# The first norm of the second block: context half made during the preceding down GEMM, latent half 256 columns wide

### What does this kernel compute?

```python
x = first_block(x, ...)                 # ends in a layer norm with ln_g, ln_b
xl, xc = x, ctx                         # second_block
...
hl = modulate_2(xl, norm_mix_g[0], sh1l, sc1l)   # RMS norm, then scale and shift
hc = modulate_2(xc, norm_mix_g[0], sh1c, sc1c)
yc, yl = even_mixer(hc, hl, even_w_in[0], ...)   # starts with hc @ w_in, hl @ w_in
```

### What was edited?

The context tokens are loaded while `out11` runs (behind its panel 5 instead of behind its last). ScalarE squares them behind the split of panel 5, TensorE sums them behind panel 5's products, and ScalarE and VectorE normalize and split the context half before the last accumulator is ready. The layer norm's last step (gain and bias) is applied by the squaring activation, and VectorE writes the same values beside it. Root, reciprocal and chunks run on the 256 latent columns alone. `evengate` gets a high buffer of its own, 128 columns wide; its high part (ScalarE) and low part (VectorE instead of GpSimd) and the high and low parts of the first `even` panel are made beside the chain. The `stage_end` between the blocks goes, and 14 dummy matmuls replace 42. Other norms only count their semaphores from another start; a few buffers move.

```diff
-        kept_hi = {"evengate": region(E_T, KD, PANEL, of=arena_r), "up0": region(UC + 4096, KD, PANEL, of=arena_r)}
-        kept_hi["even"] = kept_hi["evengate"]
-
-        def input_chunks(slot, consts, bias, mem, panels, root):
+        kept_hi = {"even": region(E_T, KD, PANEL, of=arena_r), "up0": region(UC + 4096, KD, PANEL, of=arena_r)}
+        kept_hi["evengate"] = region(E_T + 2048, KD, P, of=arena_r)
...
+                        if g.name == "out11" and i == 5:
+                            sp.wait_ge(S("cond_done"), CARRY["even"][0])
+                            sp.dma_start(X[:, :, 0:T], xs[:, :, 0:T]).then_inc(S("context_loaded"), 16)
...
                     if i in (3, 5, 7):
                         mean_pair(g, (i - 3) // 2)
+                    if i == 5 and g.name == "out11":
+                        for k in range(KD):
+                            pe.wait_ge(S("rms_sq"), k + 1)
+                            mm = pe.matmul(mix[:, 2, 0:T], ones_d[:, :], H[:, k, lat], start=(k == 0), stop=(k == KD - 1))
+                        mm.then_inc(S("rms_ready"), 1)
...
-                busy((42, 42, 42, 13, 0)[n])
+                busy((14, 42, 42, 13, 0)[n])
...
-                    if l == DEPTH - 1 and f == 1:
-                        stage_end(pe, count)
...
-                rms_norm(rms, both)
+                rms_norm(rms, both if l == 1 else lat)
...
-            low(G["evengate"], 0, 0)
-            for name in ("even", "up0"):
-                groups(pool, G[name], lambda it, u, g=G[name]: low(g, it, u))
+            pool.wait_ge(S("low_made"), split_count(G["even"], 0, 0, 1))
+            for u in range(1, G["even"].n):
+                low(G["even"], 0, u)
+            groups(pool, G["up0"], lambda it, u: low(G["up0"], it, u))
...
-                else:
-                    for k in range(KD):
-                        act.wait_ge(S("scaled"), n * KD + k + 1)
-                        c = (3 * l + j) * KD + k
-                        act.eng.activation(X[:, k, lat], X[:, k, lat], ACT.Identity, scale=col("ln_g", c), bias=col("ln_b", c))
-                act.drain().then_inc(S("x_ready"), 1)
+                    act.drain().then_inc(S("x_ready"), 1)
+
+            def context_squares():
+
+                act.wait_ge(S("context_loaded"), 48)
+                for k in range(KD):
+                    act.activation(H[:, k, lat], X[:, k, ctx_tok], ACT.Square).then_inc(S("rms_sq"), 1)
+
+            def context_norm(gain, shift):
+
+                act.activation(rms_cols[:, 16:17], eps_ln, ACT.Sqrt)
+                act.wait_ge(S("rms_ready"), 1)
+                act.activation(std[:, lat], mix[:, 2, 0:T], ACT.Sqrt, bias=eps_rms).then_inc(S("rms_std"), 1)
+                for k in range(0, KD, 2):
+                    act.wait_ge(S("rms_scaled"), k + 2)
+                    for i in (k, k + 1):
+                        act.activation(in_raw[0][i][:, ctx_tok], H[:, i, ctx_tok], ACT.Identity, scale=gain(i, 1), bias=shift[:, i, 1:2])
+                        act.activation(H_r[:, i, ctx_tok], in_raw[0][i][:, ctx_tok], ACT.Copy).then_inc(S("rms_parts"), 1)
+
+            def first_rms_norm(n, gain, shift):
+
+                g = G["evengate"]
+                act.wait_ge(landed[g.p0 % SLOTS], 16 * (g.p0 // SLOTS + 1))
+                act.activation(kept_hi["evengate"], half_panel(g, 0, 0), ACT.Copy).then_inc(S("high_made"), 2)
+                for k in range(KD):
+                    act.wait_ge(S("scaled"), n * KD + k + 1)
+                    c = (3 * DEPTH - 1) * KD + k
+                    act.activation(squares[:, k, 0:T], X[:, k, lat], ACT.Square, scale=col("ln_g", c), bias=col("ln_b", c)).then_inc(S("rms_sq"), 1)
+                high_kept(G["even"], 0, 0, 0)
+                act.wait_ge(S("rms_ready"), 2)
+                act.activation(std[:, 0:T], mix[:, 0, 0:T], ACT.Sqrt, bias=eps_rms).then_inc(S("rms_std"), 1)
+                high_kept(G["even"], 0, 0, 1)
+                for k in range(KD):
+                    act.wait_ge(S("rms_scaled"), KD + k + 1)
+                    act.activation(in_raw[0][k][:, lat], H[:, k, lat], ACT.Identity, scale=gain(k, 0), bias=shift[:, k, 0:1])
+                    act.activation(H_r[:, k, lat], in_raw[0][k][:, lat], ACT.Copy).then_inc(S("rms_parts"), 1)
...
                     for i in range(2, 8):
                         high(out, 0, i)
+                        if out.name == "out11" and i == 5:
+                            context_squares()
+                    if out.name == "out11":
+                        context_norm(gain, shift)
                     layer_norm(n, l, 2 * f, G[f"out{l}{f}"])
                     n += 1
-                    if l == DEPTH - 1 and f == 1:
-                        stage_end(act, count)
-            rms = 0
+            first_rms_norm(n - 1, gain, shift)
+            rms = 1
...
-                    for j in range(2):
-                        high_kept(g, 0, 0, j)
...
+                    if g.name == "out11" and n == 3:
+                        context_norm()
                     b = wait_ready(dve, g, 0, n)
                     for j in range(2):
                         k = 2 * n + j
                         i = stt(X[:, k, lat], acc[b][:, j * T:j * T + T], mod1[:, gate0 + k:gate0 + k + 1], X[:, k, lat], ALU.mult, ALU.add)
                     i.then_inc(free[b], 1)
+
+            def context_norm():
+
+                gains(0, "norm_mix_g_2", 8)
+                dve.wait_ge(S("rms_std"), 1)
+                dve.reciprocal(std[:, lat], std[:, lat])
+                for k in range(0, KD + 2, 2):
+                    if k < KD:
+                        dve.tensor_tensor(H[:, k:k + 2, ctx_tok], X[:, k:k + 2, ctx_tok], bc(std[:, lat], 2), ALU.mult).then_inc(S("rms_scaled"), 2)
+                    if k >= 2:
+                        for i in (k - 2, k - 1):
+                            dve.wait_ge(S("rms_parts"), i + 1)
+                            dve.tensor_tensor(in_lo[0][i][:, ctx_tok], in_raw[0][i][:, ctx_tok], H_r[:, i, ctx_tok], ALU.subtract)
+
+            def gains(l, name, s0, streams=(0, 1)):
+
+                for v in streams:
+                    stt(gain2[:, :, v], mods2[:, l, s0:s0 + 8, v], 1.0, cols[:, COL[name] + 8 * l:COL[name] + 8 * l + 8], ALU.add, ALU.mult)
+                dve.drain()
+
+            def first_rms_norm():
+
+                c = COL["ln_g"] + (3 * DEPTH - 1) * KD, COL["ln_b"] + (3 * DEPTH - 1) * KD
+                for k in range(KD):
+                    dve.wait_ge(S("rms_sq"), KD + k + 1)
+                    dve.tensor_scalar(X[:, k, lat], X[:, k, lat], cols[:, c[0] + k:c[0] + k + 1], cols[:, c[1] + k:c[1] + k + 1], ALU.mult, ALU.add)
+                g = G["evengate"]
+                dve.wait_ge(S("high_made"), split_count(g, 0, 0, 1))
+                dve.tensor_tensor(half_panel(g, 0, 0, slots_r), half_panel(g, 0, 0), kept_hi["evengate"], ALU.subtract).then_inc(S("low_made"), 2)
+                dve.wait_ge(S("rms_std"), 2)
+                dve.reciprocal(std[:, 0:T], std[:, 0:T])
+                for k in range(KD + 2):
+                    if k < KD:
+                        dve.tensor_tensor(H[:, k, lat], X[:, k, lat], std[:, 0:T], ALU.mult).then_inc(S("rms_scaled"), 1)
+                    if k >= 2:
+                        dve.wait_ge(S("rms_parts"), KD + k - 1)
+                        dve.tensor_tensor(in_lo[0][k - 2][:, lat], in_raw[0][k - 2][:, lat], H_r[:, k - 2, lat], ALU.subtract).then_inc(S("rms_out"), 1)
+                low(G["even"], 0, 0)
...
-                        dve.wait_ge(S("x_ready"), n)
-                        stage_end(dve, count)
-            rms = 0
+            first_rms_norm()
+            rms = 1
             for l in range(DEPTH):
                 mod2 = mods2[:, l, :, :]
-
-                def gains(name, s0, streams=(0, 1)):
-                    for v in streams:
-                        stt(gain2[:, :, v], mod2[:, s0:s0 + 8, v], 1.0, cols[:, COL[name] + 8 * l:COL[name] + 8 * l + 8], ALU.add, ALU.mult)
-                    dve.drain()
-
-                gains("norm_mix_g_2", 8)
                 if l == 1:
+                    gains(1, "norm_mix_g_2", 8)
                     dve.memset(ones_g, 1.0 / 512)
-                rms_norm(rms, both)
-                rms += 1
+                    rms_norm(rms, both)
```

More of the change, by code:

```diff
@@ L251, in program @@
         biasC = sb("bias_causal", [P, 4, T])
+        poolw_r = sb_r("pool_blocks_r", [P, DEPTH, 2, P])
         poolw = sb("pool_blocks", [P, DEPTH, 2, P])
@@ L405, in program, with input_chunks @@
         squares2 = region(UC, KD, 2 * T)
-        kept_hi = {"evengate": region(E_T, KD, PANEL, of=arena_r), "up0": region(UC + 4096, KD, PANEL, of=arena_r)}
-        kept_hi["even"] = kept_hi["evengate"]
-        def input_chunks(slot, consts, bias, mem, panels, root):
+        kept_hi = {"even": region(E_T, KD, PANEL, of=arena_r), "up0": region(UC + 4096, KD, PANEL, of=arena_r)}
```

(51 more changed lines are left out.)

### What does the profiler show before the change?

One profiled execution on the slowest core, in us unless ns is written; L12 is line 12 of the kernel. 1 busy time (PEld: TensorE's weight loads), 2 busy tenths in 40 slices (PEclk: granted clock), 3 DMA queues, 4 the chain that ended last, 5 costly groups with the idle time before them and its releaser, 6 DMA issues.

```text
span 3071.1 us, 47677 instructions
## 1 busy us (share of the span) xinstructions
PE 2793.7 (91%) x18018; PEld 2354.5 (77%) x18018; DVE 1876.8 (61%) x3226; ACT 1029.5 (34%) x1331; POOL 197.3 (6%) x89
## 2 busy tenths in 40 slices
PE   3999998999999998999899567999999899969998
PEld 3998877899998887899778445587744767648887
DVE  6784254677785854657474665477732676762881
ACT  2432132443543124153454342333300644431211
POOL 0000000000000000000044000144300000000000
PEclk9999999999999998999999678999999999979999
DMA  8786634577673932456252101122244221103441
GB/s 302 277 321 239 220 107 152 202 260 280 222 274 132 344 136 83 165 179 241 88 197 78 64 1 62 55 96 96 98 172 162 79 73 56 69 14 126 154 171 71
DMA packets 107882, 469.60 MB, mean 153 GB/s; under 512 B 7020, under 2 KB 58808, under 8 KB 60088
## 3 DMA queue, kind: packets, MB, share of 16 engines
q1 hardware_dynamic: 107704, 467.19, 42.0%
HBM read 466.10 MB, written 1.06 MB: 152 GB/s over the span
## 4 chain that ended last, share of the span: by engine, by line
issue 52%; PE 31%; DVE 8%; DVEq 5%; ACT 2%; ACTq 1%; POOLq 0%
PE accs L795 9%; PE accs L683 4%; DVEq L2602 2%; PE accs L696 2%; PE accs L697 2%; PE accs L698 2%; DVE arena L2579 2%; PE accs L1144 2%; PE accs L1145 1%; PE accs L1146 1%; DVE normed L86 1%; ACT arena L76 1%; PE mix L1195 1%; PE mix L842 1%; DVE arena L86 1%
## 5 line engine op out<-in xcount | busy, mean ns | idle before, releaser
L696 PE MATMUL accs<-normed_r,arena_r 128*128 128x256 f32 (+2 forms) x1864 | 587.3, 315 | 19.3 <-DVEq L2028 6.6
L697 PE MATMUL accs<-arena_r 128*128 128x256 f32 (+1 forms) x2090 | 594.0, 284 | 0.0
L698 PE MATMUL accs<-normed_r,panel_r 128*128 128x256 f32 (+2 forms) x1872 | 586.4, 313 | 0.0
L683 PE MATMUL accs<-normed,panel 128*128 128x256 f32 x2176 | 483.6, 383 | 6.4 <-ACTq L474 3.0
L683 PEld LDWEIGHTS accs<-normed,panel 128*128 128x128 f32 x2176 | 414.0, 192 | 70.7 <-ACTq L474 4.3
L697 PEld LDWEIGHTS accs<-arena_r 128*128 128x128 f32 x2090 | 394.6, 189 | 2.2 <-issue 0.2
L696 PEld LDWEIGHTS accs<-normed_r,arena_r 128*128 128x128 f32 (+1 forms) x1864 | 351.9, 189 | 57.4 <-issue 14.8
L86 DVE TENSOR_TENSOR panel_r<-panel,arena_r 128x1024 fp32r<-128x1024 f32 (+1 forms) x240 | 319.7, 1332 | 124.1 <-ACTq L1391 85.1
L1390 ACT ACTIVATE arena_r<-panel 128x1024 fp32r<-128x1024 f32 (+1 forms) x240 | 275.3, 1147 | 321.9 <-PE accs L698 113.8
L698 PEld LDWEIGHTS accs<-normed_r,panel_r 128*128 128x128 f32 (+1 forms) x1872 | 351.7, 188 | 24.3
L2579 DVE SCALAR_TENSOR_TENSOR arena<-accs,vectors,arena 128x189 f32<-128x189 f32 (+2 forms) x704 | 279.2, 428 | 95.8 <-issue 63.0
(11 more groups left out here) (378 smaller groups left out, 4159.8 us busy)
## 6 DMA issues: line engine op xcount, KB each, us to landing
panel<-w SPq DMA_DIRECT2D x250, 1024.0 KB, 4.9
panel<-w SPq DMA_DIRECT2D x48, 1408.0 KB, 7.9
cond_panel<-wc SPq DMA_DIRECT2D x53, 1024.0 KB, 7.0
normed<-wc SPq DMA_DIRECT2D x45, 1024.0 KB, 7.5
arena<-wc SPq DMA_DIRECT2D x21, 1024.0 KB, 6.7
residual<-xs SPq DMA_DIRECT2D x2, 1024.0 KB, 11.1
residual<-wc SPq DMA_DIRECT2D x1, 1024.0 KB, 13.4
residual<-crows SPq DMA_DIRECT2D x2, 512.0 KB, 8.6
```

What stands on the lines that cost most here:

```text
L683: mm = pe.matmul(acc[b][:, o:o + ntok], w[:, k * PANEL + j * P:k * PANEL + j * P + P], rhs(k), start=(k == 0), stop=(k == KD - 1))
L696: pe.matmul(out, hi[:, k, 0:m], src_hi(k), start=clear and k == 0, stop=False, skip_group_check=True)
L697: pe.matmul(out, hi[:, k, 0:m], src_lo(k), start=False, stop=False, skip_group_check=True)
L698: mm = pe.matmul(out, lo[:, k, 0:m], src_hi(k), start=False, stop=last and k == n - 1, skip_group_check=True)
```

### What were the times without the change?

| what | value |
|---|---|
| time, median of 3 (lowest to highest) | 3074.62 us (3071.11 to 3078.48) |
| profiled execution | 3071.11 us, span 3071.1 us |
| PE busy | 2793.7 us (91%) |
| DVE busy | 1876.8 us (61%) |
| ACT busy | 1029.5 us (34%) |
| POOL busy | 197.3 us (6%) |
| TensorE from 1500 to 1510 us | busy 1.58 of 10 us, granted clock 0.74 |
| TensorE from 1530 to 1540 us | busy 7.76 of 10 us, granted clock 0.61 |
| TensorE from 1540 to 1550 us | busy 6.27 of 10 us, granted clock 0.67 |

### What was expected?

A chain hopping between ScalarE, VectorE and TensorE, not TensorE, was taken to bound the stretch. Its terms put the first feature panel at 1529 us against 1546.4, 17.4 us less; forecast 3057 us, range 3049 to 3066.

### Faster or slower?

Change in run time: -0.91%.

| | changed | before | ratio (95% interval) |
|---|---|---|---|
| first comparison, 4 runs each | 3046.0 us (3044.03 to 3052.08) | 3075.94 us (3071.11 to 3078.48) | 0.9909 (0.9895 to 0.9923) |
| second comparison, changed kernel run again, 4 runs | 3049.88 us (3048.25 to 3051.79) | 3072.7 us | 0.993 (0.9914 to 0.9947) |

Over all runs of this study the changed kernel's 8 have a median of 3048.6 us and the 35 of the kernel before 3072.7 us: 24.1 us less. One more run of the kernel before was a slow one, 3919.02 us at a granted clock of 0.684, and is left out. The profiled execution took 3044.03 us, span 3042.2 us; TensorE is busy for 2773.0 us (91%), VectorE 1886.8, ScalarE 1031.4, GpSimd 188.9 us.

A forecast was written before the change was run, and what follows sets the result against it.

The forecast's parts named there:

- The sum of the chain: Last down GEMM to first feature panel: that panel starts at 1529 us against 1546.4, 17.4 us less.
- the context sums: Eight sums added inside the last down GEMM, which TensorE bounds: taken as 3.5 us of added time.
- squares: In the chain, eight squares with drains, applying gain and bias themselves: 5.3 us, ending at 1513 us.
- chunks: In the chain, eight chunks of two 256-wide activations with drains: about 1.25 us each, ending at 1527 us.
- The context work: Between GEMM panels, fits barely: about 10 us of ScalarE from 1484 ends near 1495 us, the GEMM at 1497.
- the fear that it would hold up the panel splits: In the down GEMM, context squares and chunks delay splits; GEMM stalls some 25 us, 3082 us; chance of slower 0.03.
- The step that failed: Feature GEMM behind the chain: busy on TensorE, so it shifts whole with the 17.4 us gained ahead of it.

The follow-up runs named there:

- the first pair: Profiled traces of the changed kernel and the kernel before, from the first comparison: 3046.0 us changed, 3075.94 us before.
- a second pair: Traces of the kernel before and the changed kernel, each run once more unchanged: 3071.15 us before, 3049.88 us changed.

### Why was the prediction right in its sum and wrong in its time?

**The main cause.** The chain between the last down GEMM and the first feature product became shorter: from the layer norm's root to that product it takes 24.3 and 24.4 us in two traces of the changed kernel and 45.4 and 45.0 in two of the kernel before, and the GEMM pays 3.5 us for it between traces with the same clock ahead of the added sums (4.4 in the first pair, where it differed). With the context half alone put back into the chain the kernel took 9.9 us longer than the changed kernel on the same chip, with the panel splits alone put back 6.0 us longer. With the layer norm's write-back alone put back the trace shows 2.5 us more in the chain, but the four timed runs 7.0 us more. By the traces the three come to 8.3, 7.1 and 2.5 us, 17.9 of the 19.7 us that the stretch up to the end of the first feature panel has gained. The rest was not put back: the meeting of the engines, for which the trace of the kernel before leaves 0.5 us between the end of the write-back and the squares, and 28 of the 42 dummy matmuls that fill TensorE's wait behind the root (with 14 the kernel takes 3048.6 us, with none 3047.58).

**The sum of the chain was right.** Forecast were 17.4 us less at the first feature product; counted from a common mark ahead of the GEMM (the issue of a load) the traces show 16.7 us, and 17.1 in a second pair. The forecast had the GEMM end at 1497 us and the first feature product at 1529, 32 us later; the changed kernel shows 31.9 (1491.9 to 1523.83 us). Its terms hold too: the context sums were put at 3.5 us and took 3.62, squares at 5.3 and took 5.38, chunks at about 1.25 us each and came every 1.17. The context work did fit into the GEMM, and the fear that it would hold up the panel splits did not come true: the last context chunk was done at 1489.1 us, ahead of the GEMM's last accumulator.

**The step that failed.** The feature GEMM behind the chain "is busy on TensorE and shifts whole", said the prediction. It became shorter as well. Before, 14 of the 48 products of the first feature panel ran at half clock, 0.43 us apart (granted clock 0.50); changed, all ran at 1.00, 0.23 us apart, and the panel was 2.8 us shorter (14.1 against 11.3 us; 14.0 against 11.3 in the second pair). The prediction priced the waits of TensorE and not what they do to its clock.

Two things that the change took away share in this. One is the slow pace ahead of the panel: before, the small gate panel got a group of three products every 1.72 us and the clock fell to 0.51; changed, it gets one every 1.17 us and the clock stays at 1.00. The other is the wait for the panel's own split, 3.73 us before and 0.56 changed. With the slow pace alone put back (512-wide chunks) 3 of the 48 products ran at half clock and the panel was 0.6 us longer than changed; with the splits alone put back, at the quick pace, about 7 did and it was 1.6 us longer. The dummy matmuls are not the reason: without the 14 of them the clock was 0.50 at the start of the gate panel and 1.00 in the feature panel, and the kernel took 3047.58 us. The Trainium skill, "TensorE: Matmul & The Clock Gate", Part 1, says of the gate that "the default state is throttled, and activity releases the throttle"; the trace agrees, with 0.51 at the wider gaps between groups and 1.00 at the narrower ones. But the pace alone does not settle the clock: in a later up GEMM, where groups come every 1.72 us in all the traces, it stayed at 1.00 in six of eight.

**Then the base.** The first comparison's 29.9 us are larger than what the runs bear out: 8 runs of the changed kernel against 35 of the kernel before give 24.1 us. The common mark ahead of the GEMM, behind identical instructions, lies anywhere from 1403.6 to 1410.5 us in eight traces, and the profiled pair happened to be 5.9 us apart there. Of the 28.9 us between the spans of that pair 16.7 are the chain, 2.8 the clock of the feature panel, 5.9 this scatter and 3.5 lie behind the panel. The forecast range, 3049 to 3066 us, left 8 us below the forecast of 3057, and the last three come to 12; even the median of all 8 runs, 3048.6 us, is just outside it. That the sum of the chain was good to 1 us is the prediction's merit; that the first comparison missed the range by 3 us and not by less is in part chance.

**What stays open.** 24.1 us by the runs against 19.7 (the mean of two pairs of traces) by the stretch leave 4.4 us. About 1.4 of them lie in the first panel of the next up GEMM, 450 us on: in 6 us of it the clock was 0.50 in both traces of the kernel before and 1.00 in all six traces of the others. The windows of TensorE there, before and then changed:

```profile
1973.12:1979.12 6.00, 5.55 (x13) 3.70 (x13) 1.97 (x3) 2.87 (x5) 0.00 (x0) 0.50 0.00 0
```

```profile
1947.24:1953.24 6.00, 4.50 (x19) 3.15 (x18) 2.07 (x3) 3.84 (x7) 0.50 (x1) 1.00 0.00 0
```

Why the clock differs there, where the instructions are the same, was not tried. The rest cannot be told from scatter: from the end of the first feature panel to the end of the program two traces of before took 1510.6 and 1511.3 us, the changed kernel 1507.1 and 1507.9, and it without the dummies 1511.1. Open too is the layer norm's write-back: put back alone it costs 2.5 us in the chain of its trace and 7.0 in the time of its four runs.

### What carries over to other kernels?

Price a chain that hops between engines by its rows, and then look at the granted clock of the matmuls that come behind it: if the chain feeds TensorE in groups with gaps and then makes it wait for the next panel, removing both can also give that panel its clock back, here 2.8 us on top of 16.7. Work that is independent of the chain (another stream's half, a panel's split) may go into a GEMM that TensorE bounds, at the price of its own matmuls, here 3.62 us of them and 3.5 us of GEMM. Before a gain of less than one per cent is explained by the trace, measure how far a mark behind identical instructions moves between executions: here 7 us.

### What did the hardware show that was not expected?

GpSimd's subtraction holds VectorE. In the kernel before, one 512-wide multiplication of the chunks takes 2.68 us where the others take 0.69, while GpSimd splits the gate panel beside it; from the timelines of VectorE (narrow window) and GpSimd:

```profile
1524.27 2.68 DVE L86 TENSOR_TENSOR normed<-residual,std 128x512 f32<-128x512 f32 x1
...
1523.81 2.59 POOL L1351 TENSOR_TENSOR panel_r<-panel,arena_r 128x1024 fp32r<-128x1024 f32 x1 [0.18 <-issue]
...
1529.44 0.69 DVE L86 TENSOR_TENSOR normed<-residual,std 128x512 f32<-128x512 f32 x1
```

It shows again with the splits alone put back, 2.02 against 0.43 us for the first 256-column chunk, and not in the changed kernel, where VectorE makes that split itself in 1.23 us ahead of the reciprocal. The Trainium skill, "GPSIMD Engine Reference", Key points, says that GpSimd shares its SBUF interfaces with VectorE and contends with VectorE instructions that have two SBUF inputs; both instructions here have two, and the traces agree.

An activation with gain and bias per partition is dearer than one without: eight 256-wide squares took 5.38 us with them and 3.90 us without, so folding a 4.04 us write-back into them gained 2.5 us.
The Trainium skill, "ScalarE: Activation LUTs", What ACT_TABLE_LOAD costs, says that each per-partition pointer operand of an activation adds about 93 ns; two would make 186 ns, an estimate from that figure, and the trace agrees with (5.38 − 3.90) / 8 = 0.185 us apiece.
